# Eight groups a round in a state space scan, its angle tables made in the feed-forward ahead of it, and narrow products put side by side

## The chip, the cores and the metric

The kernel runs on one core of a Trainium2 chip. The metric is the time of one execution on the device, in microseconds. The core has five engines that work at once, each through its own instructions in order: TensorE (PE in the profile; PEld is its loading of weights) multiplies matrices, VectorE (DVE) and ScalarE (ACT) work element by element, GpSimd (POOL) does the same more slowly and issues transfers, SyncE (SP) issues transfers. They wait for one another by semaphores. TensorE's clock has two levels, 1.2 and 2.4 GHz; the profile gives the granted clock as a share of the upper one.

## The reference, cut to what matters

Two transformer blocks follow each other on 512 tokens of width 1024 (528 with 16 meta tokens in the first).

```
h = h + 0.5 * swiglu(rmsnorm(h))                    # first feed-forward
q, k, v, u, g_attn, g_ssm = split(rmsnorm(h) @ w_in)
attn = sliding_window_attention(q, k, v, sinks)
y = s5_ssm(u, ...)                                  # per group: x_t = lambda * x_(t-1) + B u_t (complex),  y_t = Re(C x_t) + d u_t
h = h + (sigmoid(g_attn) * attn + sigmoid(g_ssm) * glu(gelu(y))) @ w_out
h = h + 0.5 * swiglu(rmsnorm(h))
...
c_q = rms_norm(h @ w_in)                            # second block: latent attention; its query norm
log_a = log_sigmoid((a @ w_a2 + b_a)) / 16          # gated linear attention; a = x @ w_in[:, 3072:3088], 16 columns
```

The state space layer has 32 groups of 16 channels and 64 complex states a group, so real and imaginary parts fill 128 rows. lambda = magnitude * exp(i * angle).

## The kernel before

Activations lie transposed, 128 features on the partitions and the tokens along the free dimension. Each large product is done in split form (`mm3`, lines 576 to 578): an operand is a high and a low half, and three products, high by high, high by low and low by high, are summed. Weights come in units of 128 columns: SyncE loads them into three buffers `raw` (about 1 MB each), ScalarE rounds the high half `uh` (line 549), VectorE subtracts it for the low half `ul` (line 564), and TensorE uses both. The order on each engine is written out by hand: one function per engine and stage (`ssm_pe`, `ssm_act`, ...), and in the feed-forward small side steps (`s5_pe`, `s5_dve`, `s5_act`) that are taken one by one between units. PSUM has eight banks, taken round robin (`bk.take`).

State space layer. In the first feed-forward, GpSimd and VectorE make three products of parameters for every four groups (`products`, `hq` from 0 to 7): the matrix into the state, the matrix out of it, and the same with its halves turned. TensorE turns the first over and makes a kernel for the first tokens (`s5k`, line 1417: four products, 16 columns of weights each). They go to memory as `scr_m` and `scr_b`. In the stage itself tokens are cut into 66 blocks of 8, and the recurrence runs over blocks. GpSimd sends u to memory and back so that each group has its 8 x 16 inputs on 128 rows (`UB`). For each `hq`, `scan_in_pe` multiplies into the state, once as it is and once with its halves exchanged (two products of 64 columns; line 1593); `scan_in_dve` turns the result by a cosine and a sine table, scans along the blocks with the magnitudes, and makes a cosine and a sine version of the states; `scan_out_pe` sums three products for every group (lines 1627, 1629, 1630); ScalarE copies them out to `UP`, and every second `hq` GpSimd sends `UP` to memory (`scr_y`). The tables are made just ahead of use (`tables_dve`, `tables_act`): a product of angle and block number, reduced to one turn (`wrap`, six operations), shifted for the cosine, two sines, and a copy of the magnitudes. MM, MT and TT, three buffers each, hold the matrices and the tables; SyncE loads MM and MT of `hq` once the way out of `hq - 3` is done (line 1510).

Between them TensorE does the units k (two), v (two, as five tiles of tokens) and the first q, so that VectorE's scan lies beside them. At the end comes q1, and then products with Q, which VectorE makes when GpSimd has the outputs under way and the masks made.

Later: the query norm's 16 one-column products stand in one block (line 2296) after the first queries. In the last mixer, the gate's input is a product of 8 times 16 columns (line 3342) in front of the unit gq0; its result has 16 rows, and `gate_pe` contracts over these.

Of the kernel before, what the change touches and what calls it, by code (L numbers as in the profile page):

```python
# [22 lines left out]
H2 = [(0, 512)]  # L23
# [245 lines left out]
def program(nc, A, out):  # L269
    with ExitStack() as ctx:  # L270
# [22 lines left out]
        d_kz, d_m0, d_m1, d_m2, d_k, d_b = (landing(n) for n in ("d_kz", "d_m0", "d_m1", "d_m2", "d_k", "d_b"))  # L293
        d_mm = [landing(f"d_mm{i}") for i in range(3)]
# [72 lines left out]
        W = [rbuf[:, 264 * i:264 * i + 264] for i in range(2)]  # L367
        MM = [mS(f"MM{i}", [128, 3, 512]) for i in range(3)]
        MT = [mS(f"MT{i}", [128, 4, 128]) for i in range(3)]
        TT = [mS(f"TT{i}", [128, 3, 264]) for i in range(3)]  # L370
        CW, SW = (a[:, :].rearrange("p (h g k) -> p h g k", h=2, g=4) for a in accs)
# [69 lines left out]
        wa = mR("wa", [128, 8, 16])  # L441
        wa2 = mR("wa2", [16, 512])
        aTt = mR("aTt", [16, 512])
# [3 lines left out]
        scr_m = nc.dram_tensor("scr_m", (8, 128, 3, 512), F32, kind="Internal").ap()  # L447
        scr_k = nc.dram_tensor("scr_k", (16, 32, 240), F32, kind="Internal").ap()
# [131 lines left out]
        def lin(e, name, X, halves, key, xs=None, cols=None, u=None, frees=True):  # L580
# [7 lines left out]
            for hf, (t0, n) in enumerate(halves):  # L588
                b = bk.take(e, key + (hf,))
                for k in range(kc):  # L590
                    x = k if xs is None else xs[k]
                    s_lo.wait_ge(e, (tag, x))
                    i = mm3(e, psum[0:w1 - w0, b, 0:n], hi[:, k, w0:w1], lo[:, k, w0:w1], xh[:, x, t0:t0 + n],
                            xl[:, x, t0:t0 + n], k == 0, k == kc - 1)
# [149 lines left out]
        def lin_tok(e, names, X, tiles, ncols, key):  # L744
# [3 lines left out]
            for ui, name in enumerate(names):  # L748
# [3 lines left out]
                for ti, t0 in enumerate(tiles):  # L752
                    b = bk.take(e, key + (ti,)) if ui == 0 else bk.of[key + (ti,)]
                    for k in range(kc):
                        x = k0 + k
                        s_lo.wait_ge(e, (tag, x))
                        i = mm3(e, psum[:, b, 0:ncols], xh[:, x, t0:t0 + 128], xl[:, x, t0:t0 + 128], hi[:, k, 0:ncols],
# [584 lines left out]
        def products(hq):  # L1342
            return [(8, (lam(sLr, hq, 0, 8, True), par(sP1, hq, 8)), (lam(sLi, hq, 0, 8, True), par(sP2, hq, 8)), ADD),
                    (9, (lam(sLr, hq, 0, 9), par(sQ1, hq, 9)), (lam(sLi, hq, 0, 9), par(sQ2, hq, 9)), ADD),
                    (8, (lam(sLr, hq, 1, 8), par(sQ2, hq, 8)), (lam(sLi, hq, 1, 8), par(sQ1, hq, 8)), SUB)]

        def s5_dve(e):
            yield
            for hq in range(8):
                for j, (J, _, (a, b), _) in enumerate(products(hq)):  # L1350
                    if (hq, j) == (0, 0):
                        s_par.wait_ge(e, "s5")
                    else:
                        s_pool.wait_ge(e, ("s5", hq, j - 1) if j else ("s5", hq - 1, 2))
                    e.tensor_tensor(block(bgB, J), a, b, MUL).then_inc(*s_dv.up(("s5", hq, j)))
                    yield
                    yield

        def s5_pool(e):
            s_par.wait_ge(e, "s5")  # L1360
            e.memset(bgC[0:16, 0:112], 0.0).then_inc(*s_pool.up("kz"))
            s_pool.wait_ge(e, "kz")
            e.dma_start(scr_k[:, :, 0:112], bgC[0:16, 0:112].unsqueeze(1).to_broadcast([16, 32, 112])).then_inc(
                *d_kz.up("kz"))
            yield
            for hq in range(8):
                gs = slice(4 * hq, 4 * hq + 4)
                for j, (J, (a, b), _, op) in enumerate(products(hq)):
                    yield
                    if j == 0 and hq:  # L1370
                        d_m2.wait_ge(e, ("m", hq - 1))
                    if j == 1:
                        s_mm.wait_ge(e, ("s5t", hq))
                    if j == 2:
                        s_mm.wait_ge(e, ("s5k", hq))
                        d_m1.wait_ge(e, ("m", hq))
# [5 lines left out]
                    yield  # L1382
# [3 lines left out]
                    elif j == 1:  # L1386
# [5 lines left out]
                        e.dma_start(scr_k[:, gs, 112:240], bgC[0:16, 0:512].rearrange("p (g n) -> p g n", g=4)).then_inc(  # L1392
                            *d_k.up(("k", hq)))
                    else:
                        s_pool.wait_ge(e, ("s5", hq, 2))
                        e.dma_start(scr_m[hq, :, 2, :], bgA[:, 0:512]).then_inc(*d_m2.up(("m", hq)))
            d_kz.wait_ge(e, "kz")
            d_k.wait_ge(e, ("k", 7))
            for j in range(8):
                e.dma_start(scr_b[16 * j:16 * j + 16, :, :], scr_k[:, :, 112 - 16 * j:240 - 16 * j]).then_inc(*d_b.up("b"))  # L1400
# [2245 lines left out]
```

## Time and profile before

| | us |
|---|---|
| median of the runs | 2656.38 (2653.89 to 2656.81, three runs) |
| the profiled execution | 2651.49 |
| its span, from the first to the last instruction | 2649.7 |
| TensorE busy | 2601.3 (98%) |
| VectorE busy | 1672.5 (63%) |
| ScalarE busy | 1045.1 (39%) |
| GpSimd busy | 342.6 (13%) |

The chain of work that ended last is TensorE for 88% of the span and VectorE for 6%. Each product with fp32 operands leaves two records in the trace, each with split operands (fp32r) one. A record's time includes the end of a pipeline: records overlap, so what a run of products costs is read from one start to the next.

### The profile page before, as it was taken

The numbers are of one execution on the slowest core, as the hardware profiler recorded it, in microseconds if no ns is written. First come the engines' busy times: TensorE is split into PE (matmuls) and PEld (weight loads), VectorE is DVE, ScalarE is ACT, GpSimd is POOL, SyncE is SP. The second block draws the span as 40 slices with busy tenths as digits, with TensorE's granted clock in tenths as the row PEclk, the third lists the DMA queues.
The fourth block names the chain that finished last, engine by engine and source line by source line (L and its number), as shares of the span: only waits on it lengthen the run. The fifth ranks groups of instructions, "written<-read, shape, count | busy, mean of one in ns | idle before, by whom it ended". The sixth has DMA issues, their size and how long they took to land.

```text
span 2649.7 us, 35313 instructions
## 1 busy us (share of the span) xinstructions
PE 2601.3 (98%) x14596; PEld 2226.5 (84%) x14596; DVE 1672.5 (63%) x2605; ACT 1045.1 (39%) x1682; POOL 342.6 (13%) x359
## 2 busy tenths in 40 slices
PE   7999999999999999999999999999999999999999
PEld 7999999976688888888788798888887879888887
DVE  6854755758656534536775777647675477764765
ACT  4222333234434322225562545424454355433435
POOL 1133423020001000011000050000221014000031
PEclk9999999999999999999999999999999999999999
DMA  5243343531133233322121222332332222233332
GB/s 151 90 126 99 110 140 120 165 96 37 42 117 99 80 110 105 92 80 68 44 70 55 68 88 88 100 107 86 98 97 80 80 80 73 79 119 95 92 92 64
DMA packets 292727, 244.02 MB, mean 92 GB/s; under 512 B 19837, under 2 KB 285575, under 8 KB 292567
## 3 DMA queue, kind: packets, MB, share of 16 engines
q1 hardware_dynamic: 282503, 226.40, 27.5%
q0 software_dynamic: 5616, 13.22, 1.7%
q8 instruction: 115, 1.88, 0.3%
q10 hardware_dynamic: 4448, 2.16, 0.3%
q14 instruction: 45, 0.37, 0.0%
HBM read 230.70 MB, written 13.14 MB: 92 GB/s over the span
## 4 chain that ended last, share of the span: by engine, by line
PE 88%; DVE 6%; ACT 3%; issue 1%; POOL 1%; DMA 0%; SPq 0%; ACTq 0%; POOLq 0%; DVEq 0%
PE ps L576 27%; PE ps L577 27%; PE ps L578 27%; DVE ul L564 1%; PE ps L2520 1%; ACT uh L549 1%; PE ps L778 1%; PE ps L1593 1%; PE ps L2492 1%; PE ps L1839 0%; PE ps L1937 0%; DVE rbuf L793 0%; PE ps L1904 0%; PE ps L2444 0%; PE ps L2445 0%
## 5 line engine op out<-in xcount | busy, mean ns | idle before, releaser
L564 DVE TENSOR_TENSOR ul<-raw,uh 128x1024 fp32r<-128x1024 f32 (+3 forms) x416 | 527.6, 1292 | 334.5 <-ACT uh L549 333.7
L576 PE MATMUL ps<-OH,uh 128*128 128x512 f32 (+1 forms) x1736 | 644.7, 371 | 4.5 <-DVE ul L564 3.8
L578 PE MATMUL ps<-OH,ul 128*128 128x512 f32 (+1 forms) x1736 | 638.5, 368 | 0.0
L577 PE MATMUL ps<-OL,uh 128*128 128x512 f32 (+1 forms) x1736 | 638.4, 368 | 0.0
L549 ACT CAST uh<-raw 128x1024 fp32r<-128x1024 f32 (+3 forms) x416 | 412.2, 1025 | 164.3 <-PE ps L578 126.9
L576 PEld LDWEIGHTS ps<-OH,uh 128*128 128x128 f32 x1736 | 327.3, 189 | 66.9 <-issue 7.1
L578 PEld LDWEIGHTS ps<-OH,ul 128*128 128x128 f32 x1736 | 327.3, 189 | 54.6
L577 PEld LDWEIGHTS ps<-OL,uh 128*128 128x128 f32 x1736 | 327.4, 189 | 54.3 <-issue 1.2
L577 PE MATMUL ps<-HL,uh 128*128 128x512 f32 (+2 forms) x946 | 320.3, 339 | 0.0
L576 PE MATMUL ps<-HH,uh 128*128 128x512 f32 (+2 forms) x946 | 320.0, 338 | 0.0
L578 PE MATMUL ps<-HH,ul 128*128 128x512 f32 (+2 forms) x946 | 318.8, 337 | 0.0
L576 PE MATMUL ps<-XH,uh 128*128 128x264 f32 (+1 forms) x992 | 312.2, 315 | 3.1 <-DVE Q L863 1.5
L577 PE MATMUL ps<-XL,uh 128*128 128x264 f32 (+1 forms) x992 | 306.2, 309 | 0.0
L578 PE MATMUL ps<-XH,ul 128*128 128x264 f32 (+1 forms) x992 | 305.8, 308 | 0.0
L576 PEld LDWEIGHTS ps<-XH,uh 128*128 128x128 f32 x992 | 189.4, 191 | 22.4 <-issue 13.8
L576 PEld LDWEIGHTS ps<-HH,uh 128*128 128x128 f32 x946 | 177.7, 188 | 22.8 <-issue 0.9
L578 PEld LDWEIGHTS ps<-XH,ul 128*128 128x128 f32 x992 | 189.6, 191 | 8.5
L577 PEld LDWEIGHTS ps<-XL,uh 128*128 128x128 f32 x992 | 189.6, 191 | 7.1
L577 PEld LDWEIGHTS ps<-HL,uh 128*128 128x128 f32 x946 | 177.6, 188 | 20.8 <-issue 0.5
L578 PEld LDWEIGHTS ps<-HH,ul 128*128 128x128 f32 x946 | 177.9, 188 | 19.7
L809 POOL TENSOR_TENSOR acc<-acc,tmp 128x512 f32<-128x512 f32 (+2 forms) x56 | 69.2, 1236 | 672.2 <-ACT tmp L799 667.9
L2681 POOL TENSOR_TENSOR acc<-H 128x512 f32<-128x512 f32 x4 | 8.6, 2144 | 939.4 <-DVE H L2920 623.2
(455 smaller groups left out, 3714.1 us busy)
## 6 DMA issues: line engine op xcount, KB each, us to landing
raw<-in_ffn_w SPq DMA_DIRECT2D x40, 1024.0 KB, 5.2
raw<-in_ffn_w_up SPq DMA_DIRECT2D x40, 1024.0 KB, 5.0
raw<-in_ffn_w SPq DMA_DIRECT2D x32, 704.0 KB, 4.3
raw<-in_ffn_w_down SPq DMA_DIRECT2D x32, 704.0 KB, 4.4
raw<-in_w_in SPq DMA_DIRECT2D x16, 1024.0 KB, 5.4
raw<-in_gla_w_in SPq DMA_DIRECT2D x12, 1024.0 KB, 5.1
raw<-in_mla_w_o SPq DMA_DIRECT2D x8, 1024.0 KB, 4.8
raw<-in_ple_w_gate SPq DMA_DIRECT2D x8, 1024.0 KB, 5.2
```

The costliest lines, as they stand in the source:

```text
L549: e.copy(h, src).then_inc(*s_whi.up((u, j)))
L564: e.tensor_tensor(l, src, h.bitcast(F32), SUB).then_inc(*s_wlo.up(("unit", u)))
L576: e.matmul(o, wh, xh, start=first, stop=False)
L577: e.matmul(o, wh, xl, start=False, stop=False)
L578: return e.matmul(o, wl, xh, start=False, stop=last)
L778: i = e.matmul(psum[:, b, 0:n], ones[:, :], tile[:, t0:t0 + n], start=j == 0, stop=j == len(parts) - 1)
L809: e.tensor_tensor(a, a, tmps[k - 1][:, t0:t0 + n], ADD).then_inc(*s_pool.up(*((tag, "acc", k, hf) for hf in hfs)))
L1593: t = e.matmul(psum[o0:o0 + n, b, 66 * g:66 * g + 66], mm[:, 0, 128 * g + c0:128 * g + c0 + n], UB[q][:, e0 + g, :], start=True, stop=True)
L2492: t = e.transpose(psum[:, b, o:o + 128], SS[h % 2][:, SO[n] + 128 * k:SO[n] + 128 * k + 128], ident[:, :])
L2520: t = e.matmul(psum[:, b, 128 * k:512], VT[:, k, 128 * (h % 2):128 * (h % 2) + 128], PTm[:, PO[k]:PO[k] + 512 - 128 * k], start=k == 0, st ...
L2681: e.tensor_tensor(a, HV[:, 0, :], HV[:, 1, :], ADD).then_inc(*s_pool.up((xt, "two")))
```

## The change

- The angle tables are made in the first feed-forward, in four rounds of eight groups (528 columns): `phases_dve` in VectorE's side steps (the shift for the cosine in the odd `hq`), `sines_act` in ScalarE's. GpSimd stores them to `scr_t`; SyncE loads them back as TT with MM and MT. The third product of parameters is gone.
- The scan runs in four rounds of eight groups. The halves are exchanged by VectorE (`SWAP`: two operations, one for each half of the partitions), so there is one product into the state per group, and two out of it. MM, MT and TT have two buffers, each for eight groups. Banks 0 to 3 are kept for the scan.
- The order on TensorE is new: two ways in, k0, half of k1, way out, the other half of k1, way in, and so on.
- The four products of `s5k` and the eight of the gate's input go to four column tiles of TensorE (rows 0, 32, 64 and 96 of the result). The gate's weights are padded to 32 columns with zeros, and `gate_pe` contracts over 128 rows, so that it sums the four parts.
- The query norm's products are taken one or two at a time between products of `uk` and `uv`.

```diff
 def phases_dve(e, hq):                      # new, VectorE, in the first feed-forward
+    q = hq // 2
+    if hq % 2:
+        ts(...); stt(...); e.tensor_scalar(phc, ...)             # shift for the cosine
+        return
+    tt(e, phs, sR8[:, 8 * q:8 * q + 8]..., kio..., MUL)
+    yield
+    wrap(e, phs, phs, phc)
+
 def s5_act(e):                              # new, behind the copy of every second s5k
+    if hq % 2:
+        sines_act(e, hq // 2)               # two sines of 528
 def s5_pe(e):
-    t = e.matmul(psum[0:16, b, 128 * g:128 * g + 128], sP1[:, 4 * hq + g, :], ...)
+    t = e.matmul(psum[32 * g:32 * g + 16, b, 0:128], sP1[:, 4 * hq + g, :], ...)
 def ssm_sp(e):
-    for hq in range(8):
-        i = hq % 3
-        if hq > 2:
-            s_mm.wait_ge(e, ("so", hq - 3))
-        e.dma_start(MM[i][:, :, :], scr_m[hq])
-        e.dma_start(MT[i][:, :, :], scr_b[:, 4 * hq:4 * hq + 4, :])
+    for q in range(4):
+        i = q % 2
+        if q > 1:
+            s_mm.wait_ge(e, ("so", q - 2))
+            s_dv.wait_ge(e, ("sc", q - 2))
+        e.dma_start(MM[i][:, :, :, :], scr_m[2 * q:2 * q + 2]...)
+        e.dma_start(TT[i][:, :, :], scr_t[q])
+        e.dma_start(MT[i][:, :, :], scr_b[:, 8 * q:8 * q + 8, :])
+        if q < 2:
+            loads(e, first_u + 4 + q)
 def scan_in_pe(e, ...):
-    for g in range(4):
-        for b, o0, n, c0 in ((bA, 0, 128, 0), (bB, 0, 64, 64), (bB, 64, 64, 0)):
-            t = e.matmul(psum[o0:o0 + n, b, ...], mm[:, 0, ...], UB[q][:, e0 + g, :], start=True, stop=True)
+    for h in range(2):
+        for g in range(4):
+            t = e.matmul(psum[:, b[h], ...], mm[:, h, 0, ...], UB[q][:, 4 * h + g, :], start=True, stop=True)
 def scan_out_pe(e, ...):
-    e.matmul(o, mt[:, g, :], UB[q][:, e0 + g, :], start=True, stop=False)
-    e.matmul(o, mm[:, 1, cols], CW[:, i, g, :], start=False, stop=False)
-    t = e.matmul(o, mm[:, 2, cols], SW[:, i, g, :], start=False, stop=True)
+    e.matmul(o, mt[:, 4 * h + g, :], UB[q][:, 4 * h + g, :], start=True, stop=False)
+    t = e.matmul(o, mm[:, h, 1, ...], x[:, 4 * h + g, :], start=False, stop=True)
 def ssm_pe(e):
+    scan_in_pe(e, 0)
+    scan_in_pe(e, 1)
+    lin(e, "k", MIX, H1, ("k", 0))
+    u = lin(e, "k", MIX, H1[:1], ("k", 1), frees=False)
+    scan_out_pe(e, 0)
+    lin_rest(e, u, MIX, H1, ("k", 1), 1)
+    scan_in_pe(e, 2)
...
+    for i in range(5):
+        value_tile_pe(e, us, i)
+        if i == 2:
+            scan_out_pe(e, 1)
+        if i == 3:
+            scan_in_pe(e, 3)
+    scan_out_pe(e, 2)
+    lin(e, HEAD[0][0], MIX, HR, HEAD[0])
+    scan_out_pe(e, 3)
 def gla_pe(e):
-    t = e.matmul(psum[0:16, b, :], wa[:, k, :], HV[:, k, :], start=k == 0, stop=k == 7)
+    j = 32 * (k % 4)
+    t = e.matmul(psum[j:j + 32, b, :], wa[:, k, :], HV[:, k, :], start=k < 4, stop=k > 3, tile_position=(0, j))
 def latent_pe(e):
-    if i == 0:
-        query_norm_pe(e)
+    queries_pe(e, i // 2, None if i else lambda: sums(2))
+    lin_tok(e, ("uv",), XK, ..., lambda: sums(1))
```

SyncE's instructions in the state space stage before; MM and MT are the matrices, `raw` a weight buffer, and a wait for `s_mm` is one for TensorE.

```order
L1510 DMA MM_110<-scr_m 128x1536 [waits d_m1,d_m0,d_m2,d_b,s_mm]
L1511 DMA MT_113<-scr_b 128x512
L1510 DMA MM_111<-scr_m 128x1536
L1511 DMA MT_114<-scr_b 128x512
L1510 DMA MM_112<-scr_m 128x1536
L1511 DMA MT_115<-scr_b 128x512
L1510 DMA MM_110<-scr_m 128x1536 [waits s_mm]
L1511 DMA MT_113<-scr_b 128x512
L1510 DMA MM_111<-scr_m 128x1536 [waits s_mm]
L1511 DMA MT_114<-scr_b 128x512
L511 DMA raw_50<-in_w_in 128x8x256 [waits s_wlo]
```

And the same place now; TT is the pair of tables, and `s_dv` a wait for VectorE.

```order
L514 DMA raw_50<-in_w_in 128x8x256 [waits s_wlo]
L1547 DMA MM_111<-scr_m 128x2x1024
L1549 DMA TT_115<-scr_t 128x1056
L1550 DMA MT_113<-scr_b 128x1024
L514 DMA raw_51<-in_w_in 128x8x256 [waits s_wlo]
L1547 DMA MM_110<-scr_m 128x2x1024 [waits s_dv,s_mm]
L1549 DMA TT_114<-scr_t 128x1056
L1550 DMA MT_112<-scr_b 128x1024
L1547 DMA MM_111<-scr_m 128x2x1024 [waits s_dv,s_mm]
L1549 DMA TT_115<-scr_t 128x1056
L1550 DMA MT_113<-scr_b 128x1024
L514 DMA raw_49<-in_w_in 128x8x256 [waits s_wlo]
```

The third and the fourth set wait each for the way out of two rounds before, and the load into `raw_49`, which holds q1 and q2, stands behind the fourth.

VectorE at the last scan before; `rbuf` with `tmp` is the scan, `ul` the lower half of a weight unit.

```order
L1606 TENSOR_TENSOR rbuf<-ps,TT_117 128x264
L1607 TENSOR_TENSOR tmp_59<-ps,TT_117 128x264
L1609 TENSOR_TENSOR rbuf<-rbuf,tmp_59 128x264
L1611 SCALAR_TENSOR_TENSOR rbuf<-TT_117,rbuf 128x264
L1618 TENSOR_TENSOR acc_65<-rbuf,TT_117 128x4x65
L1619 SCALAR_TENSOR_TENSOR acc_66<-rbuf,misc,TT_117 128x4x65
L564 TENSOR_TENSOR ul<-raw_51,uh 128x1024
L564 TENSOR_TENSOR ul<-raw_49,uh 128x1024 x2
```

And now.

```order
L1787 TENSOR_SCALAR V<-ps,misc 128x256 x2
L567 TENSOR_TENSOR ul<-raw_51,uh 128x1024
L567 TENSOR_TENSOR ul<-raw_49,uh 128x1024 x2
L1627 TENSOR_TENSOR rbuf<-ps,TT_115 128x528
L1629 TENSOR_TENSOR tmp_58<-ps,TT_115 64x528 x2
L1632 TENSOR_TENSOR rbuf<-rbuf,tmp_58 128x528
L1634 SCALAR_TENSOR_TENSOR rbuf<-tmp_60,rbuf 128x528
L1641 TENSOR_TENSOR acc_66<-rbuf,TT_115 128x8x65
L1643 TENSOR_TENSOR tmp_58<-rbuf,TT_115 64x8x65 x2
L1645 TENSOR_TENSOR acc_66<-acc_66,tmp_58 128x8x65
```

The lower halves of q0, q1 and q2 stood behind the last scan and stand ahead of it now.

ScalarE in the first feed-forward, where the first sines come in; `HH` is the high half of a hidden row, `bgC` the copy of the kernels, the activation on `tmp` the tanh, those on `acc_66` and `mbuf` the sines.

```order
L1121 CAST HH<-tmp_58 128x528
L1472 COPY bgC<-ps 128x128
L1116 ACTIVATE tmp_60<-tmp_61 128x528
L1377 ACT_TABLE_LOAD
L1377 ACTIVATE acc_66<-acc_66 128x528
L1378 ACTIVATE mbuf<-mbuf,misc 128x528
L552 CAST uh<-raw_50 128x1408
```

Before, the rounding of `raw_50` followed the tanh at once.

## Rows read from the trace of the kernel before

**Rows 1.** The page: busy time of TensorE, share of the span, instructions.

```profile
PE 2601.3 (98%) x14596; PEld 2226.5 (84%) x14596; DVE 1672.5 (63%) x2605; ACT 1045.1 (39%) x1682; POOL 342.6 (13%) x359
```

**Rows 2.** Windows: length, busy time of each engine, granted clock, DMA share, GB/s.

```profile
100.00:427.00 327.00, 326.54 (x2664) 322.92 (x2664) 185.13 (x229) 87.55 (x109) 112.99 (x96) 1.00 0.37 115
453.00:467.00 14.00, 14.00 (x99) 12.74 (x98) 10.09 (x23) 3.30 (x6) 9.79 (x19) 0.76 0.38 80
477.50:485.00 7.50, 7.50 (x52) 7.43 (x51) 5.67 (x14) 2.36 (x5) 0.57 (x1) 0.77 0.77 271
511.00:542.00 31.00, 30.32 (x193) 26.31 (x191) 18.77 (x41) 8.92 (x15) 3.80 (x11) 0.89 0.56 188
```

**Rows 3.** Timeline of TensorE, the scan: start, length, line, operation, shape, count.

```profile
453.16 5.59 PE L1593 MATMUL ps<-UB,MM 128*128 128x66 f32 x48
...
467.04 0.33 PE L1627 MATMUL ps<-UB,MT 128*128 128x66 f32 x2
...
469.67 2.55 PE L1593 MATMUL ps<-UB,MM 128*128 128x66 f32 x24
472.15 0.44 PE L1627 MATMUL ps<-UB,MT 128*128 128x66 f32 x2
```

**Rows 4.** Timeline of GpSimd, second inputs of the scan.

```profile
451.68 4.32 POOL L1537 DMA_DIRECT2D UB<-scr_u  x8 [3.16 <-DMA scr_u<-UP]
```

**Rows 5.** DMA issues, 428 to 545 us: queue, count, KB each, median us to landing.

```profile
raw<-in_w_in SPq DMA_DIRECT2D x6, 1024.0 KB, 7.3
MT<-scr_b SPq DMA_DIRECT2D x8, 256.0 KB, 4.8
...
UB<-scr_u POOLq DMA_DIRECT2D x32, 33.0 KB, 2.2
```

**Rows 6.** Timeline of SyncE, a set of matrices and the weights behind it.

```profile
493.15 0.32 SPq L1510 DMA_DIRECT2D MM<-scr_m  x1
...
493.99 0.43 SPq L511 DMA_DIRECT2D raw<-in_w_in  x1
```

**Rows 7.** Groups of VectorE in the stage: busy us, mean ns, idle before.

```profile
L1611 DVE TENSOR_TENSOR_SCAN rbuf<-TT,rbuf 128x264 f32<-128x264 f32 x8 | 5.7, 707 | 0.3
L1609 DVE TENSOR_TENSOR rbuf<-rbuf,tmp 128x264 f32<-128x264 f32 x8 | 3.5, 433 | 0.3
```

**Rows 8.** Timeline of TensorE, the stage's end; idle time before a row in brackets.

```profile
535.59 0.48 PE L576 MATMUL ps<-XH,uh 128*128 128x512 f32 x1
...
542.85 0.47 PE L576 MATMUL ps<-XH,uh 128*128 128x512 f32 x1 [1.46 <-DVE Q L863]
```

**Rows 9.** Timeline of TensorE, one kernels' product in the first feed-forward.

```profile
133.49 1.05 PE L1417 MATMUL ps<-bgA,sP 128*16 128x128 f32 x8
```

**Rows 10.** Timelines of ScalarE, VectorE, TensorE at 160 us; ScalarE's table load.

```profile
160.09 0.64 ACT L1109 ACTIVATE tmp<-tmp 128x528 f32<-128x528 f32 x1
...
162.03 1.63 DVE L564 TENSOR_TENSOR ul<-raw,uh 128x1408 fp32r<-128x1408 f32 x1 [4.43 <-ACT uh L549]
...
164.75 0.28 PE L576 MATMUL ps<-HH,uh 128*128 128x264 f32 x1
...
L1963 ACT ACT_TABLE_LOAD x1 | 1.3, 1283 | 0.0
```

**Rows 11.** Timelines of TensorE and VectorE, last mixer: gate input, column pairs.

```profile
1989.01 7.04 PE L3342 MATMUL ps<-H,wa 128*16 128x512 f32 x16
...
1990.62 0.69 DVE L3127 SCALAR_TENSOR_TENSOR H<-tmp,H 128x512 f32<-128x512 f32 x1
...
2106.92 1.08 PE L3271 MATMUL ps<-ST,GQ 128*64 128x256 f32 x8
```

**Rows 12.** Windows, as in rows 2, at the query norm.

```profile
1245.40:1249.00 3.60, 3.60 (x34) 3.56 (x32) 3.20 (x5) 1.00 (x2) 0.00 (x0) 1.00 0.00 0
1249.00:1252.50 3.50, 3.50 (x18) 3.50 (x18) 2.27 (x3) 3.35 (x7) 0.00 (x0) 0.52 0.01 2
1252.50:1256.00 3.50, 3.50 (x26) 3.42 (x26) 2.86 (x9) 2.85 (x7) 0.00 (x0) 0.99 0.24 77
```

More of the change, by code:

```diff
@@ L578, in mm3, with lin @@
             return e.matmul(o, wl, xh, start=False, stop=last)
-        def lin(e, name, X, halves, key, xs=None, cols=None, u=None, frees=True):
+        def lin(e, name, X, halves, key, xs=None, cols=None, u=None, frees=True, along=None):
             if u is None:
@@ new lines, in ssm_pe @@
+            lin(e, "k", MIX, H1, ("k", 0))
[3 more added lines that the diff above has]
+            scan_in_pe(e, 2)
+            b = bk.take(e, "vmix")
+            for i, t0 in enumerate(VT0):
+                t = e.matmul(psum[:, b, i:i + 1], mbuf[:, t0:t0 + 128], ident[:, 0:1], start=True, stop=True)
+            t.then_inc(*s_mm.up("vmix"))
+            us = [next_unit(e, "v"), next_unit(e, "v")]
@@ new lines, in ssm_pe, with lin_rest @@
+            for i in range(5):
[7 more added lines that the diff above has]
+            scan_out_pe(e, 3)
+            bk.kept = []
+        def lin_rest(e, u, X, halves, key, hf):
+            hi, lo, _ = halves_of(u)
+            xh, xl, tag = X
+            t0, n = halves[hf]
+            b = bk.take(e, key + (hf,))
+            for k in range(8):
+                i = mm3(e, psum[:, b, 0:n], hi[:, k, :], lo[:, k, :], xh[:, k, t0:t0 + n], xl[:, k, t0:t0 + n], k == 0,
+                        k == 7)
+            i.then_inc(*s_mm.up(key + (hf,), ("unit", u)))
@@ new lines, in value_tile_pe @@
+        def value_tile_pe(e, us, i):
+            xh, xl, tag = MIX
+            b, t0 = bk.take(e, ("v", i)), VT0[i]
+            for k in range(8):
+                hi, lo, _ = halves_of(us[k // 4])
+                t = mm3(e, psum[:, b, 0:256], xh[:, k, t0:t0 + 128], xl[:, k, t0:t0 + 128], hi[:, k % 4, 0:256],
+                        lo[:, k % 4, 0:256], k == 0, k == 7)
+                if i == 4 and k == 3:
+                    t.then_inc(*s_mm.up(("unit", us[0])))
+            t.then_inc(*s_mm.up(("v", i), *([("unit", us[1])] if i == 4 else [])))
@@ new lines, in ssm_dve @@
+            feed_lo(e, "v")
+            feed_lo(e, "v")
+            keys_scaled_dve(e, 0)
+            scan_in_dve(e, 1)
+            keys_scaled_dve(e, 1)
+            s_mm.wait_ge(e, "vmix")
+            e.tensor_copy(vmix, P("vmix", 5)).then_inc(*bk.free(s_dv, "vmix", "vmix"))
+            scan_in_dve(e, 2)
+            s_dv.wait_ge(e, "vmix")
+            value_scaled_dve(e, 0)
+            value_scaled_dve(e, 2)
+            feed_lo(e, HEAD[0][0], 3)
+            scan_in_dve(e, 3)
+            value_scaled_dve(e, 4)
@@ L2291, in query_norm_pe @@
         def query_norm_pe(e):
-            b = bk.take(e, "qss")
+            b = bk.take(e, "qss", 7)
             for n in range(4):
@@ L2585, in latent_pe, with sums @@
             bk.limit(4)
+            norm = query_norm_pe(e)
+            def sums(n):
+                for _ in range(n):
+                    next(norm, None)
             for i in range(18):
                 if i % 2 == 0 and i < 16:
-                    queries_pe(e, i // 2)
-                if i == 0:
-                    query_norm_pe(e)
+                    queries_pe(e, i // 2, None if i else lambda: sums(2))
                 if i >= 3:
```

370 lines of the change are left out of this document (184 added, 186 removed).

## The prediction, made before the changed kernel ran

> **What bounds the kernel now.** I read the page first. TensorE is busy for 98% of the span [rows 1], so only what takes time from TensorE, or makes it wait, changes the end. Next came the table of windows, asked for the stretches that the change touches. In the first feed-forward TensorE is busy for 326.54 of 327 us with 2664 products, 0.123 us each, at granted clock 1.00 [rows 2]. That is the price of one product of 264 columns below. In the state space stage (453 to 542 us) it is as busy, but the clock is 0.76, 0.77 and 0.89 in three of the stretches [rows 2]: there products run at the lower level, 1.2 GHz. Then the timeline of TensorE gave the blocks that the change rewrites.
>
> **The state space stage, what goes.** A block into the scan (24 records) lasts from 469.67 to 472.15, 2.48 us; a block out of it (24 records) from 467.04 to 469.67, 2.63 us or 0.110 us a record [rows 3]. There are eight of each: 40.9 us at full clock. After the change the way in has one product (two records) for each of 32 groups and the way out two: 64 + 128 records at 0.110 us make 7.0 + 14.0 = 21.0 us. The 19.9 us saved are on the path, since TensorE never waits here until the end of the stage.
>
> The old way in holds per group one full product and two of 64 columns beside each other. If the pair ran wholly at once, 24 records would be worth 16 times 0.110 = 1.76 us; they took 2.48 [rows 3]. The Trainium skill (TensorEngine Tiling (Array Packing), Key Properties) says that a change of the tiling mode drains TensorE; by that, eight changes in the block share the missing 0.72 us and the plain products of the new kernel leave it behind. Were it a price of the groups themselves, the new way in would cost 8 x 0.72 = 5.8 us more.
>
> The products that stay: from the end of u3 (453.16 [rows 3]) to the end of q1 (541.4, the restart at 542.85 less its wait of 1.46 [rows 8]) are 88.2 us. Less 40.9, and less what the lower clock took, are they themselves. I take a product there at 1.8 times its length: the levels stand 2 to 1, and 26 products fit into 3.5 us where 18 did at the lower one [rows 12]; a clock of 0.76 over 14 us is 6.7 us at the lower level and costs 3.0; 0.77 over 7.5 us costs 1.5; 0.89 over 31 us costs 3.0 [rows 2]. So 88.2 - 40.9 - 7.5 = 39.8 us stay, and with 21.0 the stage would need 60.8 us: without a wait it would end at 514.
>
> **The waits that come in.** Every one is found by the order of the rows and a landing time.
> (a) The way in of round 1 needs the second inputs. GpSimd issues them from 451.68 to 456.0 [rows 4], and they land 2.2 us after issue [rows 5], about 458.0. Today products of round 0 fill that time; after the change TensorE has done round 0 at 453.16 + 1.76 = 454.9. Wait: 3.1 us.
> (b) MM, MT and TT have two buffers, of 2.1 MB a round. Round 2 is issued once the way out of round 0 is through, and TensorE has only the second half of k1 (24 products, 2.9 us) to lay over it. What 2.1 MB cost: MM, MT and a weight load of 1 MB follow each other in 0.84 us [rows 6], and that load lands 7.3 us after its issue [rows 5]: 8.1 us. The bounds: MT landing 4.8 us after issue [rows 5] ends 1.05 MB after about 5.2 us, and twice that is 10.4; nothing is below the 5.2 us of half the bytes. I take 8.1. Wait: 5.2 us (2.3 to 7.5).
> The Trainium skill (DMA: Bandwidth & Descriptors, Bandwidth) has 6.15 us for 1 MB alone. Two such one after the other would be 12.3 us by that page (an estimate) and each wait 4.2 us longer, which would halve the gain of the stage; the 1.05 MB here took 5.2 us, and I stay with the rows.
> (c) Round 3 likewise, behind the way out of round 1, with one tile of v (24 products, 2.9 us) over it: 5.2 us again.
> (d) VectorE works in order, and its scan of round 3 now stands behind the lower halves of q1 and q2. Their weights are the load that SyncE issues behind round 3's MM, TT and MT. Laid out: k0 and half of k1 end at 468.6, way out 0 at 472.1, k1 at 475.1, way in 2 from 480.2 to 482.0, vmix and three tiles of v at 491.8, way out 1 at 495.3, v3 at 498.2, way in 3 from 503.4 to 505.2, v4 at 508.1, way out 2 at 511.6, q0 at 517.1. The load lands at about 495.3 + 8.1 + 3 = 506.4 (the third MB at the rate of the two before), two halves of weights take some 3.4 us more, and the scan at most 8.3 us (eight operations of twice 0.433 us and a scan of twice 0.707 [rows 7]): 518.1. So the way out of round 3 waits 1.0 us and ends at 521.6. Else VectorE is no bound: 18.8 of 31 us busy [rows 2], and the tables, more than half of its work here, are gone.
> (e) Today the last way out ends at 535.59 and TensorE starts the next product at 542.85, having stood 1.46 us for Q on VectorE [rows 8]: outputs to memory and back, masks, then Q. That chain of 7.26 us is not touched and runs beside q1 (5.5 us). New restart: 521.6 + 7.3 = 528.9.
> Without a loss of clock the stage gains 542.85 - 528.9 = 14.0 us. Now four stretches lose 7.5 us, each behind a run of narrow products; I keep one loss of 2.5 us for each of the two 5 us waits, with the narrow block behind it, and none for the rest: **9.0 us gained** (no loss: 14; all four as now: 6.5; both waits at 10.4 us besides: 2).
>
> **The first feed-forward.** TensorE has no slack, so each detour counts. The kernels' product is 8 records, 1.05 us [rows 9], eight times. In four column tiles I take 0.5 us. In the last four rounds a late bank ends the same time, so 4 x 0.55 = 2.2 us are gained (0 to 4.4). Against it, ScalarE gets two sines of 528 (0.64 us each, as the tanh) and a table load (1.28 us) four times [rows 10]: 2.6 us. In round 0 they stand between the tanh that ends at 160.7 and the rounding of weights whose lower half ends at 163.66 for a product at 164.75: 1.1 us of slack [rows 10], so 1.5 us are lost. In the later rounds the next weights have 2.6 us or more. VectorE's ten operations a round are about 6.5 us four times, beside 185 of 327 us busy [rows 2] and less a third product, in pieces up to 4 us that fall where weights are ahead; hidden, but up to 4 us each if not. Net **0.7 us gained** (from 16 lost to 4.4 gained; the row on VectorE's load is nearest to nothing lost).
>
> **Gate of the second mixer.** 16 records of 0.43 us, 7.04 us in a row [rows 11]. In four column tiles, eight k in two rounds: 4 x 0.43 and two changes of mode, some 1.9 us. But the last k waits for its row from VectorE, ending at 1991.3 [rows 11], and has two records behind it: end at 1992.3 and not 1995.98, **3.7 us gained**. That tiles side by side run at once is shown for two: eight records of 256 columns, 64 wide, in 1.08 us [rows 11], where half of 0.43 us eight times would be 1.7; for four it is not. Bounds: 0 (one after the other) and 5.1. The memsets on GpSimd and three more small loads on SyncE hang on the same event as the load of today and come before the gate; queued behind them are weights, which are loaded units ahead, and I cost them at nothing (at most the 2 us of four issues of 0.5).
>
> **Query norm.** 32 one-column records, 3.6 us; behind them 18 products in 3.50 us at clock 0.52, then 26 in the same time at 0.99 [rows 12]. Spread among wide products they cost about the same 0.11 us each, as a row's length of 1 or 66 columns made no difference; the clock should stay: 3.5 us at 1.8 times the length hold 1.9 us of work, **1.6 us gained** (1.1 by the 26 products; 0 to 4).
>
> **Sum.** 9.0 + 0.7 + 3.7 + 1.6 = 15.0 us off the profiled execution's 2651.49 (2649.7 of it the span), giving 2636.5. The median of the runs shown is 2656.38, 4.9 above it; on that scale **2641.4 us**, -0.56%.
>
> **Rivals.** (1) No wait worth the name: loads faster, or lying beside more work. Then the stage ends at 514 and TensorE restarts at 515.7, 27 us gained, 33 in all: 2623. For it: the DMA share is 0.56 on average here [rows 2]; against it: the chain of buffer, load and way in has no other work to lie over.
> (2) The waits take the saving: both at 10.4 us, four losses of clock, VectorE's pieces each late by 3 us in the feed-forward. 2 - 11 + 5.4 gives 4 us lost to nothing gained: 2656 to 2660, no change.
> (3) Slower, by the clock: a wait of 5 us puts TensorE at the lower level, and short narrow blocks after it keep it there. The extra is 0.8 us for each us of work at full clock. The 14.0 us of the stage and 6.0 of the rest are gone after 25 us of such work; from way in 2 to way out 3 it is 35, which costs 28: 8 lost, 2664. For it: narrow runs do pull the clock down [rows 12]; against: behind the query norm it was back after 3.5 us of wide products [rows 12].
> (4) Column tiles don't overlap: gate and kernels gain nothing, 9.0 - 1.5 + 1.6 = 9.1 gained, 2647.
>
> **How the numbers follow.** Forecast 0.56, rival 1 0.08, rival 2 0.13, rival 3 0.13, rival 4 0.10. A measurement of this kernel tells 0.2% (5.3 us) from no change; forecast, rivals 1 and 4 are faster by more, rival 2 the same: 0.74, 0.13, 0.13. Range 2626 to 2660: below it lies only rival 1, above it rival 3.
>
> **What would show it.** In the timeline of TensorE: blocks of 1.8 us in and 3.5 us out; idle time ended by the landing of UB (about 3 us), twice by MM or MT (about 5 us each), none longer than 2 us ahead of the last way out; the restart of wide products 7.3 us behind it. At 160 us one wait for a weight half of under 2 us and none at the other sines; about 2 us for the gate; wide products behind the query norm at 0.12 us. The forecast is wrong if the waits for MM are under 2 or over 8 us, if half the stage is granted 1.2 GHz, or if TensorE falls under 320 us busy in the feed-forward.

## The result and the profile after

The changed kernel takes 2648.13 us (median of 14 runs, 2646.73 to 2651.41) against 2655.99 (14 runs, 2649.16 to 2660.94) for the kernel before. Ratio 0.9979 (95% interval 0.9972 to 0.9987): some 0.2% faster, about 5.6 us by that ratio (the two medians are 7.9 us apart). The forecast was 0.56%. The sign is right; by the ratio, the gain is less than half of it. The profiled execution of the changed kernel has a span of 2646.4 us, 3.3 less than that of before, which was one of the quicker of its kernel.

The page of the changed kernel, busy time of each engine (answers to [rows 1]):

```profile
PE 2576.4 (97%) x14404; PEld 2210.6 (84%) x14404; DVE 1660.1 (63%) x2537; ACT 1049.6 (40%) x1673; POOL 315.6 (12%) x344
```

TensorE is busy for 24.9 us less and the span is only 3.3 us shorter: some 21 us more are idle. Which, the waits of TensorE show (line, what ended the wait; us in all, times, longest):

```profile
PE ps L1614 <- DMA MT<-scr_b: 11.6, 2, 6.0
PE ps L579 <- DVE ul L567: 8.7, 9, 2.2
...
PE ps L1614 <- DVE rbuf L1627: 4.1, 1, 4.1
```

The 11.6 and the 4.1 us are new and stand in the state space stage: they are the waits (b), (c) and (a) of the prediction. The 4.1 carries VectorE's name, but that operation was long done; what came last were the second inputs, issued by GpSimd (see point 2 of the reckoning).

To find where the gain went, I laid the two traces over each other: the start of each wide product of after, less the start of the same product of before. The steps of that difference:

| place | forecast, us | measured, us |
|---|---|---|
| first feed-forward (kernels' products, sines) | -0.7 | +1.0 |
| state space stage, end of u3 to restart | -9.0 | -2.5 |
| 714 us and 1500 us, which the change doesn't touch | 0 | +1.2, +1.2 |
| query norm | -1.6 | +0.6 |
| gate of the last mixer | -3.7 | -5.1 |
| at the end of the program | -15.0 | -3.4 |

The steps add up to -3.6; the 0.2 us to the end are spread over other places. The stage alone holds 6.5 of the 11.6 us that are missing. Here are the windows of the changed kernel over its three waits (length; busy time of TensorE, weight loads, VectorE, ScalarE, GpSimd with counts; granted clock; DMA share; GB/s), to be held against [rows 2]:

```profile
453.00:458.00 5.00, 3.07 (x27) 2.93 (x26) 1.41 (x2) 3.10 (x4) 3.85 (x8) 1.00 0.27 55
458.00:463.50 5.50, 3.31 (x16) 3.34 (x17) 5.37 (x7) 1.83 (x2) 3.41 (x7) 0.71 0.37 85
463.50:472.00 8.50, 8.50 (x58) 8.50 (x58) 6.04 (x10) 0.00 (x0) 5.90 (x12) 0.79 0.34 72
...
486.00:492.00 6.00, 5.83 (x27) 5.86 (x28) 0.11 (x1) 0.00 (x0) 0.00 (x0) 0.50 0.00 0
492.00:498.00 6.00, 6.00 (x30) 6.00 (x30) 5.64 (x9) 0.00 (x0) 0.00 (x0) 0.52 0.01 3
498.00:506.00 8.00, 8.00 (x72) 8.00 (x71) 2.17 (x4) 0.48 (x1) 0.00 (x0) 1.00 0.00 0
...
519.00:526.00 7.00, 7.00 (x53) 7.00 (x52) 4.16 (x5) 1.72 (x3) 0.00 (x0) 0.81 0.66 223
```

Read the clock down the column. It is 1.00 until the first wait (456.1 to 460.2 us) and 0.5 to 0.8 in the stretch behind each of the three. Behind the second, from 486 us, all runs until 498 us at the lower level, 1.2 GHz: 57 records in 11.83 us, where the next 8 us hold 72. And behind the first, 463.5 to 472 holds wide products only, which start at the lower level too. The Trainium skill (TensorE: Matmul & The Clock Gate, HAM oscillation — how this bites in real kernels) describes this: a DMA wait between bursts of products makes the next burst start at the low clock. The windows agree.

### The profile page after: what moved, and what is told of

The parts are those of the page before. It is cut to its first block, busy times and chain, and to the rows that moved or that the text cites. A ratio compares the mean times of both kernels' runs of the same rounds, so it can differ in the third digit from the quotient of the medians.

```text
span 2646.4 us, 34830 instructions
## 1 busy us (share of the span) xinstructions
PE 2576.4 (97%) x14404; PEld 2210.6 (84%) x14404; DVE 1660.1 (63%) x2537; ACT 1049.6 (40%) x1673; POOL 315.6 (12%) x344
## 4 chain that ended last, share of the span: by engine, by line
PE 87%; DVE 6%; ACT 4%; issue 1%; DMA 1%; POOL 0%; SPq 0%; ACTq 0%; DVEq 0%; POOLq 0%
PE ps L579 27%; PE ps L580 27%; PE ps L581 27%; DVE ul L567 1%; ACT uh L552 1%; PE ps L2578 1%; PE ps L785 1%; PE ps L2550 1%; DMA MT<-scr_b 1%; PE ps L1895 0%; PE ps L1993 0%; PE ps L1614 0%; DVE rbuf L800 0%; PE ps L1960 0%; DVE zst L2521 0%
## 5 line engine op out<-in xcount | busy, mean ns | idle before, releaser
L567 DVE TENSOR_TENSOR ul<-raw,uh 128x1024 fp32r<-128x1024 f32 (+3 forms) x416 | 522.0, 1278 | 349.1 <-ACT uh L552 348.4
L1121 ACT CAST HH<-tmp 128x528 fp32r<-128x528 f32 (+1 forms) x44 | 27.6, 627 | 236.3 <-DVE tmp L1142 236.3
```

What stands on the lines that cost most here:

```text
L567: e.tensor_tensor(l, src, h.bitcast(F32), SUB).then_inc(*s_wlo.up(("unit", u)))
L1121: e.copy(HH[:, c % NH, 0:T], t).then_inc(*s_hi.up((st, "hh", c)))
```

## The experiments

Two theories stood against each other on the stage. T1: the waits take the gain, each by its own length and by the lower clock behind it. T2: the short narrow products set the lower clock, whether or not TensorE waits, as rival 3 had it in part. Further runs took the other places one by one. Each ratio below is to the kernel before; where a run is compared with the changed kernel, its median is held against 2648.13 us.

**No second set of matrices.** The loads of MM, MT and TT for rounds 2 and 3 are left out; those rounds compute with the matrices of rounds 0 and 1.

```diff
+                if q > 1:
+                    continue
                 e.dma_start(MM[i][...], scr_m[...])   # and MT, TT; the waits use q % 2
```

> The changed kernel, with the loads of matrices and tables for rounds 2 and 3 left out (those rounds use the matrices of rounds 0 and 1, so the outputs of groups 16 to 31 are not the layer's); order, narrow blocks and semaphore waits of SyncE stay. Theory 1, idle time pulls TensorE's clock down: the two waits for MT (5.6 and 6.0 us) go, and with them the stretches at 1.2 GHz behind them (way in 2 and 3 at 3.4 us, vmix and two tiles of v, v4: about 8 us), so the stage is 19 to 20 us shorter, near 2628, ways in 2 and 3 last 1.8 us each. Theory 2, short narrow blocks pull it down whether TensorE waited or not: only the 11.6 us of waits go, near 2636, ways in 2 and 3 still last about 3.4 us and v0 stays at 1.2 GHz.

Measured: 2627.35 us (2625.24 to 2631.45), ratio 0.9901 (0.9882 to 0.9920). Windows of its TensorE (length, busy time, clock, DMA share, GB/s), and its wait in the stage:

```profile
463.50:472.00 8.50, 8.50 (x46) 0.60 0.32 70
...
478.00:486.00 8.00, 8.00 (x73) 1.00 0.09 34
```

```profile
PE ps L1616 <- DMA UB<-scr_u: 6.0, 2, 4.9
```

The same narrow blocks run at clock 1.00 from 472 us on, and the ways in of rounds 2 and 3 take 1.7 to 1.9 us instead of 3.4. The one wait that is left, 4.86 us for UB, is followed by 0.60. T2 falls for plain narrow blocks as long as these, up to 3.5 us. The two waits for matrices, with what follows them, cost about 21 us (2648.13 - 2627.35), of which 11.6 are idle time.

**A unit laid over the first wait.** The unit k0 is put between the ways in of rounds 0 and 1, and ScalarE and VectorE make the halves of k1 ahead of the last inputs (the diff shows TensorE's part).

```diff
             scan_in_pe(e, 0)
-            scan_in_pe(e, 1)
             lin(e, "k", MIX, H1, ("k", 0))
+            scan_in_pe(e, 1)
```

> The changed kernel, with the unit k0 put between way in 0 and way in 1 (and the weight halves of k1 made ahead of the last inputs), so that the wait for the second inputs lies under products. Theory 1: the 4.1 us wait goes, and the 3.2 us that way in 1 and k0 lose at 1.2 GHz go with it: 7 us shorter, near 2641, way in 1 at 1.8 us. Theory 2: 4 us shorter, near 2644, way in 1 still at 3.3 us. A third possibility: the scan on VectorE comes too late for way out 0 and takes part of it back, shown as a wait of way out 0 for VectorE.

Measured: 2640.24 us, ratio 0.9949 (0.9931 to 0.9967). Its windows of TensorE and the remaining waits of the stage:

```profile
453.00:472.00 19.00, 19.00 (x164) 1.00 0.33 67
472.00:478.00 6.00, 1.25 (x11) 0.89 1.00 339
478.00:486.00 8.00, 6.06 (x28) 0.50 0.14 56
```

```profile
PE ps L1614 <- DMA MT<-scr_b: 12.6, 2, 6.7
```

19 us without a wait, at full clock; then the wait for MT, and half the clock behind it. The time is near the 2641 us of T1, and not near the 2644 of T2.

**The whole stage put in another order.** As above, and the way out of round 1 and the way in of round 2 go behind the first tile of v, with ScalarE's and VectorE's feeds in the order that this asks for. Nothing is left out.

```diff
-            scan_in_pe(e, 2)
             b = bk.take(e, "vmix")
...
                 value_tile_pe(e, us, i)
-                if i == 2:
+                if i == 0:
                     scan_out_pe(e, 1)
+                    scan_in_pe(e, 2)
                 if i == 3:
                     scan_in_pe(e, 3)
```

> As the run before, and also: way out 1 right behind the first tile of v, then way in 2, tiles 1 to 3, way in 3, tile 4, way out 2; halves of q1 to q3 behind the last scan on VectorE. Each reload then lies over two units or more. Theory 1: waits of 15.7 us and 11 us of 1.2 GHz go: 25 to 27 us shorter, 2621 to 2624, TensorE granted 1.00 in the stage. Theory 2: 15 us shorter, near 2633, with 1.2 GHz behind each block. If VectorE's order is what holds the stage, a way out waits for it by 2 us or more and the gain is below 12 us.

Measured: 2620.67 us, ratio 0.9879 (0.9857 to 0.9901). One window of its TensorE says it all:

```profile
454.00:508.00 54.00, 54.00 (x445) 1.00 0.61 197
```

Not one wait, full clock, and the narrow blocks are the same, two of them in a row for 5.3 us. All the loads are there too, so their traffic alone does not lower the clock. 27 us lay in the order of the units.

**The wait with other products behind it.** To see whether the lower clock needs a scan block right behind the wait, the way in of round 2 moves behind the second tile of v, and vmix (ten one-column records), which followed it, is made to wait for the load instead (VectorE's scan of that round moves along).

```diff
-            scan_in_pe(e, 2)
+            d_mm[0].wait_ge(e, 2)
             b = bk.take(e, "vmix")
...
+                if i == 1:
+                    scan_in_pe(e, 2)
```

> The changed kernel, with the wait for round 2's matrices where it is, but vmix and two tiles of v behind it, and way in 2 behind those. If idle time alone pulls the clock down: the first tile of v behind the wait of 5.6 us runs at 1.2 GHz (0.21 to 0.22 us a product), way in 2 at 1.8 us, and the time is within 3 us of the changed kernel's. If it takes a narrow block right behind the wait: the tiles of v run at 0.12 us, and the stage is 4 to 5 us shorter.

Measured: 2647.88 us, ratio 0.9974 (0.9961 to 0.9987). The timeline of its TensorE at the wait (start, length, operation, idle time before it), and the window around it:

```profile
487.05 2.29 PE L1684 MATMUL ps<-ident,mbuf 128*128 128x1 f32 x10 [5.40 <-DMA MT<-scr_b]
...
489.77 0.41 PE L581 MATMUL ps<-uh,XL 128*128 128x256 f32 x1
489.99 0.41 PE L579 MATMUL ps<-uh,XH 128*128 128x256 f32 x1
...
497.26 0.28 PE L579 MATMUL ps<-uh,XH 128*128 128x256 f32 x1
497.38 0.28 PE L580 MATMUL ps<-ul,XH 128*128 128x256 f32 x1
```

```profile
486.00:492.00 6.00, 4.95 (x23) 0.50 0.08 31
```

Behind the wait stands no scan block but vmix and then wide products, and they start 0.22 us apart; later ones stand 0.12 us apart. So a wait followed mostly by wide products pays too: the narrow scan block is not needed for it. The ten one-column records are still in between here; the wait for Q shown in the next experiment has wide products directly behind it.

**The old tiling without its column pairs.** Two runs on the kernel before: the two 64-wide products of each group become one of 128 columns, so that no group changes the tiling (the way in then computes another product than the scan needs); in the second of them the loads for the last set are left out too.

```diff
-  ((bA, 0, 128, 0), (bB, 0, 64, 64), (bB, 64, 64, 0))
+  ((bA, 0, 128, 0), (bB, 0, 128, 0))
```

> The kernel before, with the two products of 64 columns in the way in replaced by one of 128 (the halves of that result are not exchanged, so the layer's output is not the reference's): no change of the tiling in the scan, nothing else moved, no wait added. If the changes of tiling pulled the clock down: ways in of 1.8 us instead of 2.5, 5 to 6 us, and the clock at 1.00 in the stretches that were at 0.76, 0.77 and 0.89, up to 7.5 us: 11 to 13 us shorter than before, near 2642. If short narrow products do it, tiled or not: the same stretches at 1.2 GHz, and 5 to 6 us shorter, near 2648.

> The kernel before, with one product of 128 columns in place of the two of 64 and with the loads of matrices from the fourth set on left out (later groups use the first three sets and the halves are not exchanged, so the output is not the reference's). The narrow blocks stay, of 10 to 11 us in a row, without a change of tiling and without the waits of 1.5, 0.6 and 0.8 us that the run with the loads showed. If waits and changes of tiling pull the clock down and narrow products don't: 1.00 throughout the stage, 5.8 + 7.5 us shorter than before, 2640 to 2643. If long runs of narrow products do: the stretches at 1.2 GHz stay behind the blocks of 10 us, and it is 2646 to 2649.

Measured: 2649.11 us, ratio 0.9987 (0.9977 to 0.9997), and 2649.96 us, ratio 0.9987 (0.9977 to 0.9996). By the ratio each is only some 3.5 us shorter than before. The 11 to 13 us that were expected if changes of tiling (in the second run, tiling and waits) set the clock missed in both; the times lie nearer to the other forecasts, 2648 and 2646 to 2649. What the clock did, the windows tell. Windows of TensorE in the first:

```profile
453.00:467.00 14.00, 14.00 (x124) 1.00 0.38 86
467.00:477.50 10.50, 8.96 (x65) 0.84 0.98 311
477.50:485.00 7.50, 7.50 (x68) 1.00 0.19 59
485.00:496.50 11.50, 10.96 (x71) 0.72 0.74 261
```

Where before had 0.76 and 0.77 [rows 2] without any wait, this one has 1.00 in both stretches. So in the old kernel the pairs pulled the clock down there, and that loss the change does take away. A way in takes 1.84 us here, from 488.07 to the next product at 489.91, where it took 2.48 [rows 3]:

```profile
488.07 2.00 PE L1593 MATMUL ps<-UB,MM 128*128 128x66 f32 x16 [0.55 <-DMA MT<-scr_b]
```

The Trainium skill (TensorEngine Tiling (Array Packing), Key Properties) says that a change of tiling mode drains TensorE; the shorter way in fits that. But with shorter blocks waits for the matrices appear (1.54 us in 467 to 477.5, 0.55 us in the row above), and the clock falls behind them instead, to 0.84 and 0.72.

The second run has no such wait, and its windows are 1.00 from 453 to 485 and from 496.5 to 511. The stretch between them is not, and the run's end gives time back. The window, then the chain of waits and the timeline of TensorE at the end of the stage:

```profile
485.00:496.50 11.50, 10.99 (x81) 10.78 (x80) 9.16 (x25) 3.83 (x9) 0.56 (x1) 0.85 0.30 97
```

```profile
527.11 6.40 DMA scr_y<-UP
```

```profile
537.52 0.77 PE L576 MATMUL ps<-XH,uh 128*128 128x512 f32 x1 [5.51 <-DVE Q L863]
538.08 0.63 PE L577 MATMUL ps<-XL,uh 128*128 128x512 f32 x1
538.51 0.63 PE L578 MATMUL ps<-XH,ul 128*128 128x512 f32 x1
```

In the first of these windows the products start 0.21 us apart from 487.1 to 490.5 us, though TensorE had not waited since the scan began: ahead of it stands a run of plain narrow products from 477.1 to 487.1, the last ten of them with one column. Two other such runs, from 462.3 to 471.2 and from 506.5 to 518.0, were not followed by the lower level. So T2 is not dead for runs of this length: one of three pulled the clock down without a wait and without pairs, and which property of it did is open. The changed kernel has no run as long. At the end, the wait for Q has wide products directly behind it, and these start 0.43 us apart, later ones 0.23: a wait needs no narrow product behind it.

The store of outputs lands after 6.40 us beside loads of weights (2.35 in the profile of before) and the wait for Q is 5.51 instead of 1.46 us [rows 8]. Why the store is slower there was not tested alone.

**The sines one round later.** In the first feed-forward the first pair of sines moves from round 1's end to the head of round 2, behind the rounding of weights.

```diff
-                if hq % 2:
+                if hq % 2 and hq > 1:
                     sines_act(e, hq // 2)
...
+                if hq == 2:
+                    sines_act(e, 0)
```

> The changed kernel, with the first two sines one side step later on ScalarE, behind the rounding of the weights that they held up. If their place is the cost: the wait of 2.2 us at 163 us and the 1.6 us at 1.2 GHz behind it go: about 4 us shorter, near 2644. If the sines cost wherever they stand, because ScalarE has no free stretch there, the wait shows up at a later unit and the time stays at 2648.

Measured: 2644.14 us, ratio 0.9965 (0.9952 to 0.9977): 4.0 us less than the changed kernel, as expected. TensorE's window behind the place of the wait, first of the changed kernel, then of this one:

```profile
164.00:168.00 4.00, 2.32 (x14) 0.84 0.36 110
```

```profile
164.00:168.00 4.00, 4.00 (x35) 1.00 0.50 145
```

**Query norm in one block again**, as before the change, in the new kernel.

```diff
-                    queries_pe(e, i // 2, None if i else lambda: sums(2))
+                    queries_pe(e, i // 2)
+                if i == 0:
+                    query_norm_pe(e)
```

> The changed kernel, with the query norm's 16 products in one block behind the first queries, as before the change. If spreading them only moves the end of the sums later (1251.3 instead of 1248.9) and VectorE's rotation, which waits for them, holds TensorE: the waits of 1.8 us for QA at 1253 and of 0.8 us for QNL at 1271 go, and 1.6 us come back, near 2646.5, with the 1.6 us at 1.2 GHz behind the block again. If the clock is what counts, as predicted: about 1.6 us longer, 2649.7.

Measured: 2647.45 us (ten runs, 2644.59 to 2648.26), ratio 0.9972 (0.9963 to 0.9982). That is 0.7 below the changed kernel, with intervals that overlap: no difference that can be told. TensorE's windows, the changed kernel and then this one:

```profile
1249.00:1256.00 7.00, 5.16 (x42) 1.00 0.01 2
```

```profile
1249.00:1252.60 3.60, 3.60 (x19) 0.56 0.00 0
```

In the changed kernel's profile the clock stays, as predicted; but 1.84 of its 7 us are a new wait for the operand that VectorE scales after the sums. One loss for another. And the clock is not safe: in the profiles with k0 between the ways in, with the other order and with the gate as before, whose query norm is the changed kernel's, it falls behind this wait (0.66, 0.62 and 0.66 in the 4.5 to 5 us that follow).

**The gate as before**, in the new kernel (one row of weights, sixteen plain records, the small gate products over 16 rows).

```diff
-        wa = mR("wa", [128, 8, 32])
-        wa2 = mR("wa2", [128, 512])
+        wa = mR("wa", [128, 8, 16])
+        wa2 = mR("wa2", [16, 512])
```

> The changed kernel, with the gate's input product and the gate products of the last mixer as before the change (one column tile, 16 rows). From the two traces laid over each other: 3.6 us for the block, and 0.44 us for each of the four gate products, which contract over 16 rows in a tile of their own: 5.4 us longer, near 2653.5. If only the block counts: 3.7 us longer, 2651.8; if VectorE holds that place anyway, no difference.

Measured: 2651.57 us, ratio 0.9992 (0.9983 to 1.0001): 3.4 above the changed kernel, where 5.4 was expected. In its trace the gate is 5.1 us longer; but its 2.17 us wait at the sines, the same as that of the changed kernel, was followed by clock 1.00:

```profile
164.00:168.00 4.00, 2.31 (x19) 1.00 0.39 123
```

The trace shows the size of the gate. Behind the sines this execution is some 1.5 us shorter than the changed kernel's; that the better clock there makes up the 2.0 us in the other runs too is argued, not shown.

**Order, sines and norm block together.**

> The reordered stage, the first sines one step later and the query norm in one block, together. If the three are independent, 2620.7 less 4.0 less 1.6: near 2615. If ScalarE's later sines or the earlier first feed-forward only meet the next wait, 2617 to 2621.

Measured: 2615.73 us (2612.57 to 2616.66), ratio 0.9853 (0.9838 to 0.9869), 32 us below the changed kernel and near the 2615 expected of three independent gains. The window of the stage:

```profile
454.00:508.00 54.00, 54.00 (x429) 52.32 (x428) 36.91 (x50) 8.92 (x13) 13.21 (x25) 1.00 0.62 200
```

It beats both kernels. With the same products on TensorE as the changed kernel it is busy for 11.8 us less (2564.6 instead of 2576.4). The clock had cost 11.4 us in the stage (below), but the clock differs elsewhere as well, so the two numbers need not be the same thing.

## Why the prediction missed its size, point by point

1. **Blocks of 1.8 us in and 3.5 us out: right.** At full clock 1.70 to 1.75 and 3.49 us. The missing overlap of the column pairs was not a price of the groups, so the 5.8 us that the prediction named for that case didn't come.

2. **Waits found from order and landing times: right within about 1 us each, 2.2 in all.** Predicted 3.1, 5.2, 5.2; measured 4.11, 5.57, 6.03. The first two of them and the restart behind q1, in the timeline of TensorE, and the issue of the second inputs on GpSimd:

```profile
454.18 1.89 PE L1614 MATMUL ps<-UB,MM 128*128 128x66 f32 x16
460.19 0.60 PE L1614 MATMUL ps<-UB,MM 128*128 128x66 f32 x2 [4.11 <-DVE rbuf L1627]
...
486.17 1.09 PE L1614 MATMUL ps<-UB,MM 128*128 128x66 f32 x4 [5.57 <-DMA MT<-scr_b]
...
541.38 0.40 PE L579 MATMUL ps<-XH,uh 128*128 128x512 f32 x1
```

```profile
454.15 4.18 POOL L1573 DMA_DIRECT2D UB<-scr_u  x8 [2.12 <-DMA scr_u<-UP]
```

The inputs were issued from 454.15 instead of 451.68 [rows 4], and the wait's far end moved with them. The first feed-forward ended 1.0 us later; where the rest of these 2.5 us comes from was not followed up. The set of matrices landed 8.4 to 8.8 us after issue, against 8.1.

3. **Wait (d), VectorE's last scan, 1.0: did not come.** The scan was in time: its last operation ends at 531.28, and the way out starts at 532.25 without a wait.

4. **Restart 7.3 us after the last way out: 5.6.** In the last line above the product at 541.38 follows with no wait behind q1 (whose last product starts at 541.15), while Q is made from 542.42 only. In before the same product stood 1.46 us for Q [rows 8], and I had kept that wait as part of the chain; what freed the product from it was not followed up.

5. **Clock: this is the step that failed.** "One loss of 2.5 us for each of the two 5 us waits, with the narrow block behind it, and none for the rest": 5.0 us. Taken against their full-clock lengths, the products behind the three waits lost: way in 1 1.6, k units 1.6, way in 2 1.7, vmix 1.0, v0 to v2 2.7, way in 3 1.65, v4 1.2. That is 11.4. The wait (a) was priced at its length alone; behind (b) the lower level held from 486 to 498 us and not for one block. The stage needed 87.2 us from the end of u3 to the restart where 80.7 were forecast; of the 6.5, the clock is 6.4, the waits 2.2, points 3 and 4 give back 2.6, and 0.5 is the rest. Rival 3 had named the wait as the cause, and its price was too high: at 0.8 us for each us of work at full clock, the 11.4 correspond to 14 us of work and not to 35, since the clock was back at 467, 498 and 521.6 us, each time while wide products ran, and narrow blocks behind that did not lower it again. Nor did the prediction's own signs of being wrong show the miss: the waits for MM are between 2 and 8 us, the stage's mean clock is 0.84, which is a third of it at 1.2 GHz and not half, and TensorE is busy for 321.9 us in the feed-forward. The 2 to 1 ratio was in the rows; what I left out was asking, for each wait and not for some, what runs next and for how long.

6. **First feed-forward: -0.7 forecast, +1.0 measured.** The kernels' products gave 0.64 us each in the first four rounds, 2.5 us in all, where 2.2 were forecast. Timelines of TensorE and then of ScalarE, VectorE and TensorE at the sines (answers to [rows 9, 10]):

```profile
133.39 0.41 PE L1451 MATMUL ps<-bgA,sP 128*16 128x128 f32 x8
133.73 0.39 PE L579 MATMUL ps<-XH,uh 128*128 128x264 f32 x1
```

```profile
159.07 1.28 ACT L1377 ACT_TABLE_LOAD   x1
160.36 0.64 ACT L1377 ACTIVATE acc<-acc 128x528 f32<-128x528 f32 x1
...
161.54 1.36 ACT L552 CAST uh<-raw 128x1408 fp32r<-128x1408 f32 x1
162.93 2.69 DVE L567 TENSOR_TENSOR ul<-raw,uh 128x1408 fp32r<-128x1408 f32 x1 [5.15 <-ACT uh L552]
165.68 0.39 PE L579 MATMUL ps<-HH,uh 128*128 128x264 f32 x1 [2.18 <-DVE ul L567]
```

The late weight half was found, but its wait is 2.18 us and not 1.5: the operation on VectorE takes 2.69 us where it took 1.63 [rows 10]. GpSimd is busy beside it in both kernels, so why it is slower here is open. Most of the other 1.8 us is again the clock behind the wait, which the sum didn't have: from 166.8 to 170.1 us the products start 0.22 us apart.

7. **Query norm: -1.6 forecast, +0.6 measured.** Clock and cost of the spread products came as argued in this profile. Missing was what the sums feed: they end at 1251.3 instead of 1248.92, and the operands scaled by them are late. This row is the larger of two new waits (the other is 0.81 us, for QNL at 1271):

```profile
1253.77 0.39 PE L579 MATMUL ps<-KNH,QNH 128*128 128x256 f32 x1 [1.84 <-DVE QA L2477]
```

8. **Gate: -3.7 forecast, -5.1 measured.** The block itself gave 3.6. The rest, 1.5 us in four places, are the small gate products: they contract over 128 rows instead of 16. The timeline of before, then of after:

```profile
2001.64 1.12 PE L3155 MATMUL ps<-aTt,wa 16*128 16x512 f32 x2
2002.69 0.50 PE L576 MATMUL ps<-OH,uh 128*128 128x512 f32 x1
```

```profile
1999.62 1.02 PE L3220 MATMUL ps<-aTt,wa 128*128 128x512 f32 x2
2000.08 0.80 PE L579 MATMUL ps<-OH,uh 128*128 128x512 f32 x1
```

The next wide product starts 1.05 us behind the gate product before, and 0.46 after; some 0.2 of that is given back by the products that follow, which leaves 0.37 us in each of the four places. The diff showed the new shape; I read past it. Rival 4 falls: four column tiles overlap.

9. **714 and 1500 us, +2.4 together.** Both kernels wait there 2.1 and 2.3 us for the same operations. TensorE's windows around 714 us, before and then after:

```profile
711.00:719.00 8.00, 5.88 (x26) 1.00 0.20 66
```

```profile
709.50:717.50 8.00, 5.88 (x19) 0.79 0.21 67
```

In the profile of before the wait left the clock alone, in that of after it did not. The change does not touch this place, and the forecast had no term for it. It is no accident of two executions either: behind this wait, of 2.1 us each time, the lower level comes in all nine profiles of the changed kernel and of the experiments on it, and in none of the three of the kernel before and of the experiments on that. At 1500 us it comes in seven of the nine and in one of the three. What in the change decides it at 714 us is open. That before's own times lie 11.8 us apart would fit such waits going one way or the other, but that wasn't shown run by run.

## What to carry to other kernels

When a change takes work from the bounding engine, what lay behind that work comes into view: price each new wait as its length plus what runs next at the lower clock until the clock is back, here 11.4 us of clock on 15.7 us of waits. Then look whether the same units, in another order, cover the load; here that order was worth 27 us, five times the change itself. And when sums are spread out to spare the clock, follow what they feed.

## What the runs showed of the hardware

- Each of the 19 waits of 4.1 to 6.7 us in this stage, over all twelve profiles, was followed by a stretch at 1.2 GHz. Waits of 2.1 to 2.3 us were followed by it in some profiles and not in others: at the sines in six of seven, at 714 us in nine of twelve, at 1500 us in eight of twelve. In the kernel before without its pairs, waits of 1.54 and 0.55 us between narrow products were (0.84 and 0.72).
- Plain narrow products, 5.3 us of them in a row without a wait, left the clock at 1.00. Of three longer runs without a wait, in the kernel before without pairs and loads, one of 10.0 us was followed by a stretch at the lower level, and those of 8.8 and 11.5 us were not. The same stage with column pairs stood at 0.76 and 0.77, and without pairs at 1.00.
- Four column tiles beside each other: from the first of the eight records of the kernels' product to the next product it is 0.34 us (133.73 - 133.39), where it was 0.98 before (134.47 - 133.49).
